# The down projection of an expert mixer: one product of 512 columns in place of two of 256

## The chip, the cores and the metric

One NeuronCore of a Trainium2 chip runs the whole program. The metric is device time in microseconds of one execution. Everything is float32; products on TensorE take pairs of rounded values (float32r), so that a product of two float32 matrices is made of three products: high x high, high x low and low x high.

## The reference, cut to what matters

The program is one layer of a streaming encoder for 256 prompt tokens (after 16 learned ones) and 64 tokens of a running stream: a mixer (RWKV-7 heads and attention heads), then an expert mixer (`_peer`). The change lies in the last part of `_peer`:

```
act = gelu(einsum('thkd,td->thk', peer_u[idx], xt))
return einsum('thk,thkd->td', gate * act, peer_v[idx])
```

with 16384 experts of one neuron each, of which every token picks 8 x 16. After it comes `h = LayerNorm(ALPHA * h + peer(h))`, ALPHA = 2 ** 0.25.

## The kernel before, in words

For the 256 prompt tokens (TM = 256) the experts are not gathered: they are all computed. An earlier stage (the up stage, up to 931 us) multiplies h with all of `peer_u`, 128 experts at a time, and leaves in W (128 partitions, NI = 128 rows of 256 tokens) the weight gate x gelu of every expert for every prompt token, which is zero for those not picked. The down stage, which the change is about, then computes for 128 items e = 0 to 127

sum over e of v[e]^T W[e], with v[e] the 128 x 1024 block of `peer_v` of item e and W[e] 128 x 256.

The result has 1024 output rows in KT = 8 tiles of 128. Tile j is collected in bank j of PSUM, in columns 0 to 255 (`PS[:, j, 0:TM]`), over all 128 items. PSUM has 8 banks of 512 columns, so the down stage holds all of them, each half used.

Per item e:
- SyncE loads v[e] (512 KB) into a ring of five buffers `vraw`, paced by `s_down`, the counter of finished items.
- ScalarE (`down`, L1106) waits until item e - 2 is done, rounds W[e] to `Wh` (L1096) and v[e + 1] to `vhi` (L1099).
- VectorE (`down`, L2209) makes the rests: `Wl` = W - Wh of item e (`down_w`, L2200) and `vlo` = vraw - vhi of item e + 1 (`down_v`, L2205). Wh and Wl have two buffers each, vhi three.
- TensorE (`down`, L1640) waits for Wl and vlo of the item and then, for each of the 8 tiles, calls `three` (L1165): products of vhi with Wh, vhi with Wl and vlo with Wh, 128 x 256 each, 24 products per item, each with its own load of weights (v is the stationary operand).

The 64 stream tokens take another way beside it, and share engines with it. Their picked rows of `peer_v` are gathered: two tokens' halves in 128 partitions, 64 gathered rows n = 0 to 63, each an indirect DMA in two halves issued by GpSimd (`row_of`, L738; it waits until the row three before has been summed, as `vr` has three buffers). VectorE adds each with its coefficient to `Ys` (`gathered`, L2214). Where in VectorE's order of items each sum stands is written out: one at every second item in the loop from item 20 to 109, and the last twelve (n = 52 to 63) at the items of G_LAST, that is 110, 111, 112, 114, 115, 116, 118, 119, 120, 122, 123 and 124. GpSimd's own order is a list of gathered rows in batches (`BATCH`), among them gathers of the activations (`act_of`, L734, batches of five in the loop and six at its end) and, after rows 3, 11, ..., 59, one of eight adds (L764) that make `H1s` = H1h + H1l, the h to be added at the end.

With item 127 TensorE adds Ys, tile by tile, into columns 256 to 319 of each bank (L1651). VectorE then makes `XF[:, k] = ALPHA * H1s[:, k] + PS[:, k, 0:320]` (L2261) as each tile is done (`s_fin`), having waited for all eight adds of `H1s` (L2258). The last layer norm follows.

All waits are semaphores that are written out by hand; every engine works through its instructions in the order in which they are written. L1689 is the helper of most two-input instructions of VectorE, L788 that of ScalarE's.

Of the kernel before, what the change touches and what calls it, by code (L numbers as in the profile page):

```python
# [19 lines left out]
ALU = mybir.AluOpType  # L20
ACT = mybir.ActivationFunctionType
AX_X = mybir.AxisListType.X
F32 = mybir.dt.float32
# [4 lines left out]
P = 128  # L28
# [38 lines left out]
G_FIRST = (9, 10, 12, 14, 16, 18, 19)  # L67
G_LAST = (110, 111, 112, 114, 115, 116, 118, 119, 120, 122, 123, 124)
G0 = len(G_FIRST)
PART = 5  # L70
BATCH = [0, *range(G0, G0 + NB * DGATH + 1, PART), HD - 6, HD]
assert G0 + NB * DGATH + len(G_LAST) == HD
# [124 lines left out]
def build(nc, xT, cols, wbig, wf, w2a2, g2, keysT, ckT, cv, clf, s0T, uT, vE,  # L197
          yT, wkvo, ko, vpo, vso, lfo, sho):
    ctx = ExitStack()
    with ctx:  # L200
# [21 lines left out]
        def sem(name):  # L222
            return ctx.enter_context(nc.semaphore(name))
# [24 lines left out]
        oh = at("oh", [P, OH_SLOTS, 2, NK], hole_at)  # L248
        assert hole_at + OH_SLOTS * 2 * NK * 4 <= TAIL
        wsplit = Region(pairs_at, SBUF_END)  # L250
        Wh = [wsplit.put(f"Wh{i}", [P, TM], F32R) for i in range(2)]
        Wl = [wsplit.put(f"Wl{i}", [P, TM], F32R) for i in range(2)]


        W = at("W", [P, NI, TM], BASE)
# [208 lines left out]
        s_row = s_x  # L464
        X_DONE, GELUS_OUT = 16, 16 + 16 * NI // 4
        s_vr, s_acts = [sem(f"s_vr{i}") for i in range(VRING)], sem("s_acts")
        s_early = s_raw[0:len(EARLY)]
        EARLY_IN = [16 * sum(raw_slot(i) == q for i in range(N_ITEMS)) + 16 for q in range(len(EARLY))]
        s_ys, s_coef = sem("s_ys"), sem("s_coef")
# [19 lines left out]

        def head(h):  # L490
            return h // 2, HD * (h % 2)

        def v_home(e):

# [125 lines left out]
        def _(pool):  # L620
# [117 lines left out]
            def row_of(n):  # L738
                if n >= VRING:
                    pool.wait_ge(s_ys, n)  # L740
                else:
                    pool.wait_ge(s_down, EARLY[0] + n + 1)
                for x in range(2):
                    nc.gpsimd.indirect_dma_start(vr[n % VRING][:, 512 * x:512 * x + 512], None, vE.rearrange("a p c -> (a p) c"),  # L744
                                                 bass.IndirectOffsetOnAxis(vix[x][:, n:n + 1], 0)).then_inc(s_vr[n % VRING], 16)
# [5 lines left out]
            nc.gpsimd.sem_inc(s_rconst, 1)  # L751
            for x in range(4):
                pool.wait_ge(s_row[x], GELUS_OUT)
            for n in range(BATCH[1]):
                act_of(n)
            pool.wait_ge(s_down, 1)
            nc.gpsimd.memset(ones2[:], 1.0 / D).then_inc(s_onesg, 1)
            for b in range(len(BATCH) - 1):
                coming = list(range(BATCH[b + 1], BATCH[b + 2])) if b + 2 < len(BATCH) else []
                for n in range(BATCH[b], BATCH[b + 1]):  # L760
                    row_of(n)
                    if n % KT == 3:
                        k = n // KT
                        nc.gpsimd.tensor_tensor(H1s[:, k, :], H1h[:, k, :].bitcast(F32), H1l[:, k, :].bitcast(F32),  # L764
                                                ALU.add).then_inc(s_h1s, 1)
                    if n == BATCH[b] and coming:
                        pool.wait_ge(s_acts, 16 * BATCH[b + 1])
                    for _ in range(2 if len(coming) > BATCH[b + 1] - n else 1):
                        if coming:
                            act_of(coming.pop(0))  # L770
            for k in range(1, 4):
                pool.wait_ge(s_xf, k + 1)
                if k > 1:
                    pool.wait_ge(s_xs4, k - 1)
                nc.gpsimd.tensor_tensor(XS4[:], XF[:, 0, :] if k == 1 else XS4[:], XF[:, k, :], ALU.add).then_inc(s_xs4, 1)
# [3 lines left out]
        def _(act):  # L779
# [7 lines left out]
            def A(out, in_, f, **kw):  # L787
                return nc.scalar.activation(out, in_, f, **kw)  # L788
# [305 lines left out]
                up_rest(k, direct=(False,) * RIT)  # L1094

            def down_w(e, s):  # L1096
                A(Wh[s][:], W[:, bass.ds(e, 1), :].rearrange("p a t -> p (a t)"), ACT.Copy).then_inc(s_wh, 1)

            def down_v(x, k=0):  # L1099
                if x in EARLY:  # L1100
# [32 lines left out]
                    down(DFROM + x, k)  # L1133
            for e in range(DEND, NI):
                down(e)
            act.wait_ge(s_onesg, 2)
            act.wait_ge(s_down, NI // 2)
            own(A(SDF[:, 0:1], ones2[:, 0:1], ACT.Sqrt))
# [8 lines left out]
        def _(pe):  # L1147
# [492 lines left out]
            def down(x, k=0, start=False, stop=False):  # L1640
                e = k * DPER + x
                pe.wait_ge(s_wl, e + 1)
                pe.wait_ge(s_vlo, e + 1)
                hi_, lo_ = vhi[x % HIR], vlo[v_home(x)]
                for j in range(KT):
                    if start and j < 4:
                        pe.wait_ge(s_gm, NI - E0 - 3 + j)
                    cols_ = slice(P * j, P * j + P)
                    ins = three(PS[:, j, 0:TM], hi_[:, cols_], lo_[:, cols_], Wh[x % 2][:], Wl[x % 2][:], start, stop)
                    if stop:  # L1650
                        mm(PS[:, j, TM:TQ], Ys[:, cols_], fold[:], start=True, stop=True).then_inc(s_fin, 1)  # L1651
                if not stop:
                    ins.then_inc(s_down, 1)
# [25 lines left out]
        def _(dve):  # L1679
# [8 lines left out]
            def tt(out, a, b, op):  # L1688
                return v.tensor_tensor(out, a, b, op)  # L1689
# [509 lines left out]
                step_of(i, i)  # L2199
            def down_w(e, s):  # L2200
                dve.wait_ge(s_wh, e + 1)
                tt(Wl[s][:], W[:, bass.ds(e, 1), :].rearrange("p a t -> p (a t)"), Wh[s][:].bitcast(F32),
                   ALU.subtract).then_inc(s_wl, 1)

            def down_v(x, k=0):  # L2205
# [49 lines left out]
                    gathered(HD - len(G_LAST) + G_LAST.index(e))  # L2255


            dve.wait_ge(s_h1s, KT)  # L2258
            for k in range(KT):
                dve.wait_ge(s_fin, k + 1)  # L2260
                v.scalar_tensor_tensor(XF[:, k, :], H1s[:, k, :], ALPHA, PS[:, k, 0:TQ], ALU.mult, ALU.add).then_inc(s_xf, 1)  # L2261
# [80 lines left out]
```

## Time and profile before

| | us |
|---|---|
| median of 3 runs | 1320.34 |
| lowest and highest | 1318.03, 1320.76 |
| the profiled execution, its own time | 1318.53 |
| its span | 1316.70 |
| down stage, first product to last fold | 931.8 to 1298.9 |

The profile is of one execution. Its span reaches from the first to the last instruction; the 1.83 us between span and time lie around it. Starts are in us from the start of the span. A matmul's duration is modelled (products overlap), so the pace of TensorE is read from the starts of successive products. "Idle before" and "<-" say how long an engine stood idle ahead of an instruction, and which other ended the wait. PEld is TensorE's row of weight loads.

### The profile page before, as it was taken

The page shows a single profiled execution, that of the slowest core. Times are in us where ns is not written, and L with a number is a line of the kernel's source. Part 1 is how long each engine was busy: PE and PEld are TensorE (multiplying, and loading weights), DVE is VectorE, ACT ScalarE, POOL GpSimd, SP SyncE. Part 2 cuts the span into 40 slices and gives each one's busy share as a digit, 9 for nine tenths or more (in the row PEclk, how much of TensorE's full clock was granted, in tenths as well). Part 3 has the DMA queues.
Part 4 walks back from the last instruction along what each step waited for, and adds up shares of the span by engine and source line. Part 5 has one row for each costly group of instructions (what it writes and reads, how often), then busy time and mean ns, then how long its engine had stood idle before and what let it go on. Part 6 is the DMA issues. An engine that isn't in the chain of part 4 may idle for free.

```text
span 1316.7 us, 32800 instructions
## 1 busy us (share of the span) xinstructions
PE 1275.3 (97%) x11218; PEld 1210.3 (92%) x11218; DVE 978.2 (74%) x2116; ACT 647.5 (49%) x1454; POOL 708.9 (54%) x871
## 2 busy tenths in 40 slices
PE   8999999989999999999999999999999999999996
PEld 5977797879899999999999999999999999999995
DVE  6447778775599999578888888811587778777886
ACT  4656544322444566654444444455554444444443
POOL 6000011420554989876666666678666555555670
PEclk8999999999999999999999999999999999999998
DMA  4362220003341555554445444467498898888882
GB/s 144 119 167 63 72 80 3 3 3 121 112 145 37 143 152 145 153 152 127 127 126 127 126 127 126 128 200 208 134 299 286 274 287 275 276 283 272 278 304 73
DMA packets 113978, 206.73 MB, mean 157 GB/s; under 512 B 30394, under 2 KB 31946, under 8 KB 113706
## 3 DMA queue, kind: packets, MB, share of 16 engines
q1 hardware_dynamic: 83178, 167.83, 42.1%
q0 software_dynamic: 12288, 33.60, 7.7%
q10 hardware_dynamic: 18432, 4.20, 1.5%
q8 instruction: 54, 0.88, 0.3%
q14 instruction: 26, 0.21, 0.1%
HBM read 198.38 MB, written 7.17 MB: 156 GB/s over the span
## 4 chain that ended last, share of the span: by engine, by line
PE 80%; POOL 7%; DVE 5%; issue 4%; ACT 2%; DMA 1%; POOLq 0%; SPq 0%; DVEq 0%; ACTq 0%
PE PS L1167 21%; PE PS L1169 21%; PE PS L1168 21%; POOL hlo L706 6%; PE PS L1604 4%; PE PS L1263 1%; POOL vr L744 1%; PE PS L1447 1%; PE PS L1449 1%; PE PS L1432 1%; PE PS L1174 1%; PE PS L1162 1%; DMA wraw<-in_wbig 1%; DVE wlo L1689 1%; DVE XF L1689 0%
## 5 line engine op out<-in xcount | busy, mean ns | idle before, releaser
L706 POOL TENSOR_TENSOR hlo<-hraw,hhiq 128x256 fp32r<-128x256 f32 x512 | 393.8, 780 | 136.0 <-ACT hhiq L788 132.6
L1167 PE MATMUL PS<-H1h,hhiq 128*128 128x320 f32 x1024 | 338.6, 331 | 4.6 <-POOL hlo L706 4.2
L788 ACT ACTIVATE hhiq<-hraw 128x256 fp32r<-128x256 f32 x508 | 210.8, 418 | 235.3 <-PE PS L1169 185.7
L1169 PE MATMUL PS<-H1h,hlo 128*128 128x320 f32 x1024 | 315.7, 308 | 0.0
L1168 PE MATMUL PS<-H1l,hhiq 128*128 128x320 f32 x1024 | 315.4, 308 | 0.0
L1167 PE MATMUL PS<-Wh,vhi 128*128 128x256 f32 x1024 | 289.2, 282 | 1.1 <-DVE Wl L1689 1.1
L1169 PE MATMUL PS<-Wh,vlo 128*128 128x256 f32 x1024 | 287.9, 281 | 0.0
L1168 PE MATMUL PS<-Wl,vhi 128*128 128x256 f32 x1024 | 287.7, 281 | 0.0
L1167 PEld LDWEIGHTS PS<-H1h,hhiq 128*128 128x128 f32 x1024 | 193.3, 189 | 9.8 <-POOL hlo L706 5.7
L744 POOL DMA_INDIRECT vr<-in_vE,vix x128 | 139.8, 1093 | 113.1 <-DVE Ys L2217 85.2
L1167 PEld LDWEIGHTS PS<-Wh,vhi 128*128 128x128 f32 x1024 | 193.8, 189 | 1.9 <-DVE Wl L1689 1.7
L1169 PEld LDWEIGHTS PS<-Wh,vlo 128*128 128x128 f32 x1024 | 193.6, 189 | 0.0
L1168 PEld LDWEIGHTS PS<-Wl,vhi 128*128 128x128 f32 x1024 | 193.3, 189 | 0.0
L1168 PEld LDWEIGHTS PS<-H1l,hhiq 128*128 128x128 f32 x1024 | 193.2, 189 | 0.0
L1169 PEld LDWEIGHTS PS<-H1h,hlo 128*128 128x128 f32 x1024 | 192.2, 188 | 0.0
L1689 DVE TENSOR_TENSOR vlo<-vraw,vhi 128x1024 fp32r<-128x1024 f32 x128 | 159.3, 1245 | 27.7 <-ACT vhi L788 24.3
L788 ACT ACTIVATE Wh<-W 128x256 fp32r (+1 forms) x128 | 53.5, 418 | 184.8 <-PE PS L1169 184.8
L2148 DVE TENSOR_SCALAR oh<-iotak,pair 128x128 f32<-128x128 f32 x256 | 101.8, 398 | 46.7 <-PE PS L1604 38.8
L788 ACT ACTIVATE vhi<-vraw 128x1024 fp32r<-128x1024 f32 x128 | 133.9, 1046 | 1.7 <-DMA vraw<-in_vE 1.1
L1689 DVE TENSOR_TENSOR W<-PS,W 128x256 f32 (+3 forms) x148 | 78.2, 529 | 61.8 <-ACT gd L788 57.9
L2149 DVE TENSOR_SCALAR oh<-iotak,pair,pairg 128x128 f32<-128x128 f32 x256 | 114.9, 449 | 0.0
L1604 PE MATMUL PS<-oh 128*128 128x128 f32 x512 | 98.2, 274 | 0.0
(352 smaller groups left out, 2235.9 us busy)
## 6 DMA issues: line engine op xcount, KB each, us to landing
hraw<-in_uT SPq DMA_DIRECT2D x256, 256.0 KB, 2.7
vraw<-in_vE SPq DMA_DIRECT2D x128, 512.0 KB, 4.4
wraw<-in_wbig SPq DMA_DIRECT2D x50, 512.0 KB, 3.7
gsc<-gd ACTq DMA_DIRECT2D x128, 32.0 KB, 2.6
vr<-in_vE,vix POOLq DMA_INDIRECT x128, 5.1
xin<-in_xT SPq DMA_DIRECT2D x4, 336.0 KB, 3.9
out_yT<-XF SPq DMA_DIRECT2D x8, 160.0 KB
ckx<-in_ckT SPq DMA_DIRECT2D x2, 512.0 KB, 8.0
```

The lines of the kernel that those rows point to most:

```text
L706: nc.gpsimd.tensor_tensor(hlo[q // 2 % 4][:, cols_], hraw[q // 2 % 4][:, cols_], hhiq[q % 4][:].bitcast(F32), ALU.subtract).then_inc(s_hlo ...
L744: nc.gpsimd.indirect_dma_start(vr[n % VRING][:, 512 * x:512 * x + 512], None, vE.rearrange("a p c -> (a p) c"), bass.IndirectOffsetOnAxis( ...
L788: return nc.scalar.activation(out, in_, f, **kw)
L1162: ins = mm(PS[:, VAR_BANK, 0:S.shape[2]], c1[:], S[:, k, :], start=(k == 0), stop=(k == PAIRS[n][-1]))
L1167: mm(out, whi_, xhi, start=start, stop=False)
L1168: mm(out, whi_, xlo, start=False, stop=False)
L1169: return mm(out, wlo_, xhi, start=False, stop=stop)
L1174: mm(PS[:, bank, 0:P], ones[:], ones[:], start=True, stop=True)
L1604: ins = mm(PS[:, 4 + slot % 4, P * x:P * x + P], oh[:, o_, 0, :], oh[:, o_, 1, :], start=True, stop=True)
L1689: return v.tensor_tensor(out, a, b, op)
L2148: v.tensor_scalar(oh[:, o_, 0, :], iotak[:], pair1[:, t], None, ALU.is_equal)
L2149: ins = v.tensor_scalar(oh[:, o_, 1, :], iotak[:], pair2[:, t], pairg[:, t], ALU.is_equal, ALU.mult)
```

## The change

`Wh` and `Wl` of one slot become the two halves of one buffer `Whl` of 512 columns. For a tile that is "joined", TensorE makes one product of vhi with Whl, 512 columns wide, into the whole bank, and one of vlo with Wh into its first half: two products, and two loads of weights, in place of three. The sum of high x low is so collected apart, in columns 256 to 511 of the bank. As those columns are wanted for Ys at the end, the joining stops before: tile j is joined in items 0 to 117 + j (JOINED = 128 - 3 - 8 = 117). During item 118 + j ScalarE copies the whole bank j, times 1/ALPHA, into two rows of W that are no longer needed (rows 64 + 2j and 65 + 2j), and TensorE, which waits for that copy ahead of tile j of that item, starts the bank anew and goes on with three products per tile up to item 127. GpSimd adds the two copied halves to H1s, sixteen adds of 128 x 256 in all: those of tiles 0, 1 and 2 behind the issue of gathered rows 61, 62 and 63, the others after its last row; the second add of a tile waits for the first. VectorE's first instruction at the end waits for all 24 adds (8 of H1s and these 16). Three semaphores of earlier stages are used again (`s_clf` as `s_apart`, `s_small` as `s_cross`), both at 16 by then.

```diff
@@ -67,6 +67,8 @@
 G_FIRST = (9, 10, 12, 14, 16, 18, 19)
 G_LAST = (110, 111, 112, 114, 115, 116, 118, 119, 120, 122, 123, 124)
 G0 = len(G_FIRST)
+PARTS = NI // 2
+JOINED = NI - 3 - KT
 PART = 5
 BATCH = [0, *range(G0, G0 + NB * DGATH + 1, PART), HD - 6, HD]
 assert G0 + NB * DGATH + len(G_LAST) == HD
@@ -248,8 +250,8 @@
         oh = at("oh", [P, OH_SLOTS, 2, NK], hole_at)
         assert hole_at + OH_SLOTS * 2 * NK * 4 <= TAIL
         wsplit = Region(pairs_at, SBUF_END)
-        Wh = [wsplit.put(f"Wh{i}", [P, TM], F32R) for i in range(2)]
-        Wl = [wsplit.put(f"Wl{i}", [P, TM], F32R) for i in range(2)]
+        Whl = [wsplit.put(f"Whl{i}", [P, 2 * TM], F32R) for i in range(2)]
+        Wh, Wl = [x[:, 0:TM] for x in Whl], [x[:, TM:2 * TM] for x in Whl]
 
 
         W = at("W", [P, NI, TM], BASE)
@@ -464,6 +466,8 @@
         s_row = s_x
         X_DONE, GELUS_OUT = 16, 16 + 16 * NI // 4
         s_vr, s_acts = [sem(f"s_vr{i}") for i in range(VRING)], sem("s_acts")
+        s_apart, s_cross = s_clf, s_small
+        CLF_IN = SMALL_IN = 16
         s_early = s_raw[0:len(EARLY)]
         EARLY_IN = [16 * sum(raw_slot(i) == q for i in range(N_ITEMS)) + 16 for q in range(len(EARLY))]
         s_ys, s_coef = sem("s_ys"), sem("s_coef")
@@ -489,6 +493,9 @@
 
         def head(h):
             return h // 2, HD * (h % 2)
+
+        def part(j):
+            return W[:, PARTS + 2 * j:PARTS + 2 * j + 2, :].rearrange("p a t -> p (a t)")
 
         def v_home(e):
 
@@ -751,6 +758,16 @@
             nc.gpsimd.sem_inc(s_rconst, 1)
             for x in range(4):
                 pool.wait_ge(s_row[x], GELUS_OUT)
+            def add_parts(j):
+                pool.wait_ge(s_cross, SMALL_IN + j + 1)
+                if j == 0:
+                    pool.wait_ge(s_h1s, KT)
+                for x in range(2):
+                    nc.gpsimd.tensor_tensor(H1s[:, j, 0:TM], H1s[:, j, 0:TM], W[:, PARTS + 2 * j + x, :],
+                                            ALU.add).then_inc(s_h1s, 1)
+                    if x == 0:
+                        pool.wait_ge(s_h1s, KT + 2 * j + 1)
+
             for n in range(BATCH[1]):
                 act_of(n)
             pool.wait_ge(s_down, 1)
@@ -759,6 +776,8 @@
                 coming = list(range(BATCH[b + 1], BATCH[b + 2])) if b + 2 < len(BATCH) else []
                 for n in range(BATCH[b], BATCH[b + 1]):
                     row_of(n)
+                    if n >= HD - 3:
+                        add_parts(n - HD + 3)
                     if n % KT == 3:
                         k = n // KT
                         nc.gpsimd.tensor_tensor(H1s[:, k, :], H1h[:, k, :].bitcast(F32), H1l[:, k, :].bitcast(F32),
@@ -768,6 +787,8 @@
                     for _ in range(2 if len(coming) > BATCH[b + 1] - n else 1):
                         if coming:
                             act_of(coming.pop(0))
+            for j in range(3, KT):
+                add_parts(j)
             for k in range(1, 4):
                 pool.wait_ge(s_xf, k + 1)
                 if k > 1:
@@ -1094,7 +1115,7 @@
                 up_rest(k, direct=(False,) * RIT)
 
             def down_w(e, s):
-                A(Wh[s][:], W[:, bass.ds(e, 1), :].rearrange("p a t -> p (a t)"), ACT.Copy).then_inc(s_wh, 1)
+                A(Wh[s], W[:, bass.ds(e, 1), :].rearrange("p a t -> p (a t)"), ACT.Copy).then_inc(s_wh, 1)
 
             def down_v(x, k=0):
                 if x in EARLY:
@@ -1133,6 +1154,13 @@
                     down(DFROM + x, k)
             for e in range(DEND, NI):
                 down(e)
+                j = e - JOINED - 1
+                if 0 <= j < KT:
+                    if j < KT - 1:
+                        act.wait_ge(s_apart, CLF_IN + j + 1)
+                    else:
+                        act.wait_ge(s_down, e)
+                    A(part(j), PS[:, j, :], ACT.Copy, scale=1.0 / ALPHA).then_inc(s_cross, 1)
             act.wait_ge(s_onesg, 2)
             act.wait_ge(s_down, NI // 2)
             own(A(SDF[:, 0:1], ones2[:, 0:1], ACT.Sqrt))
@@ -1646,7 +1674,19 @@
                     if start and j < 4:
                         pe.wait_ge(s_gm, NI - E0 - 3 + j)
                     cols_ = slice(P * j, P * j + P)
-                    ins = three(PS[:, j, 0:TM], hi_[:, cols_], lo_[:, cols_], Wh[x % 2][:], Wl[x % 2][:], start, stop)
+                    if start:
+                        mm(PS[:, j, :], hi_[:, cols_], Whl[x % 2][:], start=True, stop=False)
+                        ins = mm(PS[:, j, 0:TM], lo_[:, cols_], Wh[x % 2], start=False, stop=False)
+                    elif x <= JOINED + j:
+                        mm(PS[:, j, 0:TM], lo_[:, cols_], Wh[x % 2], start=False, stop=False)
+                        ins = mm(PS[:, j, :], hi_[:, cols_], Whl[x % 2][:], start=False, stop=x == JOINED + j)
+                        if x == JOINED + j and j < KT - 1:
+                            ins.then_inc(s_apart, 1)
+                    else:
+                        if x == JOINED + j + 1:
+                            pe.wait_ge(s_cross, SMALL_IN + j + 1)
+                        ins = three(PS[:, j, 0:TM], hi_[:, cols_], lo_[:, cols_], Wh[x % 2], Wl[x % 2],
+                                    x == JOINED + j + 1, stop)
                     if stop:
                         mm(PS[:, j, TM:TQ], Ys[:, cols_], fold[:], start=True, stop=True).then_inc(s_fin, 1)
                 if not stop:
@@ -2199,7 +2239,7 @@
                 step_of(i, i)
             def down_w(e, s):
                 dve.wait_ge(s_wh, e + 1)
-                tt(Wl[s][:], W[:, bass.ds(e, 1), :].rearrange("p a t -> p (a t)"), Wh[s][:].bitcast(F32),
+                tt(Wl[s], W[:, bass.ds(e, 1), :].rearrange("p a t -> p (a t)"), Wh[s].bitcast(F32),
                    ALU.subtract).then_inc(s_wl, 1)
 
             def down_v(x, k=0):
@@ -2255,7 +2295,7 @@
                     gathered(HD - len(G_LAST) + G_LAST.index(e))
 
 
-            dve.wait_ge(s_h1s, KT)
+            dve.wait_ge(s_h1s, 3 * KT)
             for k in range(KT):
                 dve.wait_ge(s_fin, k + 1)
                 v.scalar_tensor_tensor(XF[:, k, :], H1s[:, k, :], ALPHA, PS[:, k, 0:TQ], ALU.mult, ALU.add).then_inc(s_xf, 1)
```

## Rows read from the trace of the kernel before

**Rows 1.** page, part 1: engine, busy us, share of the span, instructions

```profile
PE 1275.3 (97%) x11218; PEld 1210.3 (92%) x11218; DVE 978.2 (74%) x2116; ACT 647.5 (49%) x1454; POOL 708.9 (54%) x871
```

**Rows 2.** stretches, down stage: busy us (instructions) by engine, PEclk, DMA share, GB/s

```profile
931.80:1298.90 367.10, 365.96 (x3087) 365.15 (x3087) 289.88 (x337) 175.32 (x256) 216.16 (x205) 1.00 0.82 265
```

**Rows 3.** timeline of TensorE: first products of items 48, 56, 57, 63, 64

```profile
1068.43 0.29 PE L1167 MATMUL PS<-Wh,vhi 128*128 128x256 f32 x1
...
1091.06 0.28 PE L1167 MATMUL PS<-Wh,vhi 128*128 128x256 f32 x1
...
1093.94 0.28 PE L1167 MATMUL PS<-Wh,vhi 128*128 128x256 f32 x1
...
1111.01 0.29 PE L1167 MATMUL PS<-Wh,vhi 128*128 128x256 f32 x1
...
1113.75 0.28 PE L1167 MATMUL PS<-Wh,vhi 128*128 128x256 f32 x1
```

**Rows 4.** waits of TensorE, 1240 to 1300 us: total, times, longest

```profile
PE PS L1167 <- DVE Wl L1689: 1.1, 3, 0.5
```

**Rows 5.** timeline of TensorE in the V projection, products of 512 columns

```profile
33.70 0.39 PE L1286 MATMUL PS<-whi,hTh 128*128 128x512 f32 x1
...
35.80 0.39 PE L1286 MATMUL PS<-whi,hTh 128*128 128x512 f32 x1
...
37.18 0.86 PE L1290 MATMUL PS<-whi,hTl 128*128 128x512 f32 x3
...
41.37 0.86 PE L1290 MATMUL PS<-whi,hTl 128*128 128x512 f32 x3
```

**Rows 6.** costliest groups, ScalarE: copies of 512 columns from PSUM

```profile
L788 ACT ACTIVATE X<-PS 128x512 f32<-128x512 f32 x6 | 3.6, 595 | 3.6 <-PE PS L1459 3.6
```

**Rows 7.** timelines of ScalarE (vhi of item 119) and TensorE (item 118)

```profile
1265.51 1.04 ACT L788 ACTIVATE vhi<-vraw 128x1024 fp32r<-128x1024 f32 x1
...
1268.61 0.28 PE L1167 MATMUL PS<-Wh,vhi 128*128 128x256 f32 x1
```

**Rows 8.** GpSimd: a group of 900 to 1280 us; its timeline's end

```profile
L706 POOL TENSOR_TENSOR hlo<-hraw,hhiq 128x256 fp32r<-128x256 f32 x34 | 24.5, 738 | 5.9 <-ACT hhiq L788 5.6
...
1297.41 1.88 POOL L775 TENSOR_TENSOR XS<-XS,XF 128x320 f32<-128x320 f32 x2
```

**Rows 9.** timeline of GpSimd: issues of gathered rows 62 and 63

```profile
1276.21 1.67 POOL L744 DMA_INDIRECT vr<-in_vE,vix  x1 [0.31 <-issue]
...
1281.13 1.23 POOL L744 DMA_INDIRECT vr<-in_vE,vix  x1 [0.30 <-issue]
```

**Rows 10.** timelines of VectorE (row 63, Wl of 125) and TensorE (item 125)

```profile
1286.71 1.29 DVE L2217 SCALAR_TENSOR_TENSOR Ys<-vr,coef,Ys 128x1024 f32<-128x1024 f32 x1 [0.41 <-DMA vr<-in_vE,vix]
...
1287.91 0.42 DVE L1689 TENSOR_TENSOR Wl<-W,Wh 128x256 fp32r<-128x256 f32 x1
...
1288.85 0.28 PE L1167 MATMUL PS<-Wh,vhi 128*128 128x256 f32 x1
```

**Rows 11.** lines H1s and vlo (min/median/max ns); VectorE and GpSimd beside adds

```profile
L764 POOL TENSOR_TENSOR H1s<-H1h,H1l x8: 877/887/900, 962.6 to 1267.6; 128x320 f32<-128x320 f32 x8
...
L1689 DVE TENSOR_TENSOR vlo<-vraw,vhi x128: 1210/1225/2565, 926.0 to 1290.4; 128x1024 fp32r<-128x1024 f32 x128
...
962.09 2.51 DVE L1689 TENSOR_TENSOR vlo<-vraw,vhi 128x1024 fp32r<-128x1024 f32 x1
...
1001.08 1.24 DVE L1689 TENSOR_TENSOR Wl<-W,Wh 128x256 fp32r<-128x256 f32 x1 [0.76 <-ACT Wh L788]
...
1001.15 0.88 POOL L764 TENSOR_TENSOR H1s<-H1h,H1l 128x320 f32<-128x320 f32 x1
...
1228.21 1.26 DVE L1689 TENSOR_TENSOR Wl<-W,Wh 128x256 fp32r<-128x256 f32 x1 [0.76 <-ACT Wh L788]
```

## The prediction, made before the change was run

> **What bounds the kernel now.** I read the busy times of the page first. TensorE is busy 97% of the span and its weight loads 92% [rows 1]; what matters is which of the two sets the pace in the stage that changes. So next the view by stretches, for the down stage alone: it lasts 367.1 us, the matmul row is busy 365.96 us and the load row 365.15 us, at a granted clock of 1.00 (the 2.4 GHz level) throughout; VectorE is at 79%, ScalarE 48%, GpSimd 59%, the DMA engines 82% [rows 2]. A busy matmul row is modelled, so the true pace is read from starts, in order of time. Fifteen items of v, 360 products of 256 columns, lie between 1068.43 and 1111.01 us: 118.3 ns a product, 2.84 us an item. The quickest item of such fifteen takes 2.74 us (114.2 ns a product), the slowest 2.88 us (120.0 ns) [rows 3]. No wait shows in between, so in the body of the stage TensorE itself is the limit. Near its end it is not: between 1240 and 1300 us TensorE waits three times for VectorE's Wl [rows 4], and behind VectorE stands GpSimd, which issues the last gathered rows one straight after the other.
>
> **The products.** The change takes 3 products of 256 columns per tile of v (354.9 ns by the pace above) and makes them one of 512 and one of 256. The columns streamed are the same 768; one weight load in three goes. The down stage shows no product of 512 columns, but the V projection does, of the same type and with its own load each: 33 of them from 33.70 to 41.37 us, 232.4 ns each; a short group of six, from 35.80 to 37.18, takes 230 ns each [rows 5]. For the other end I take twice the slowest 256, 240 ns. I take the nearest rows: 232.4 + 118.3 = 350.7 ns, 4.2 ns less per tile. 512 columns cost almost exactly twice 256, so the pace goes by columns and a load is nearly hidden. The ends: 230 + 114.2 = 344.2 ns (10.7 less) and 240 + 120 = 360 ns (5.1 more). Tile j is joined in items 0 to 117+j: 8 x 118 + 28 = 972 tiles of 1024. That is 4.1 us gained, 10.4 at best, 5.0 lost at worst. In items 110 to 124, 92 of these tiles, GpSimd and VectorE set the pace, so about 0.4 us of it is lost: **3.7 us gained**.
>
> **What costs nothing.** Eight ScalarE copies of 512 columns out of PSUM, 0.6 us each [rows 6]: ScalarE is half idle. The copy of tile 0 can start when ScalarE ends vhi at 1266.55, and ends near 1267.2; TensorE, whose every later product stands behind its new wait, comes to that tile at 1268.61 [rows 7]. The copy of tile 7 is the tightest: it starts with item 125, needs 0.6 us, and TensorE comes to tile 7 about 2.5 us into it. Uncovered, each would cost TensorE up to 0.6 us; late copies push Wh of the next item back by some tenths first. The queue of SyncE is paced by the same counter as before. Fewer instructions on TensorE gain nothing, as it was never short of them. The last step on VectorE now waits for 24 instead of 8 adds of GpSimd; what covers that are items 126 and 127.
>
> **The adds on GpSimd.** Sixteen new adds of 128x256, two inputs from SBUF. The nearest row is its subtraction of that shape, 738 ns; two dependent adds of 128x320 take 1.88 us where one takes 0.89, so a hand-over is some 0.1 us [rows 8, 11]. With two hand-overs and the start of the next issue a pair is an estimated 1.8 us. Two things follow.
> First, pairs 0 and 1 stand in GpSimd's queue ahead of the issues of gathered rows 62 and 63. There GpSimd has no slack: four issues, of rows 62 and 63, follow each other from 1276.21 to 1282.36 us with only 0.3 us between them [rows 9]. So row 62 goes out 1.8 us late and row 63 3.6 us. VectorE already waits 0.41 us for row 63 to land, and behind that sum on VectorE is Wl of item 125, done at 1288.33 when TensorE needs it at 1288.85 [rows 10]. 3.6 less 0.5 of slack: **3.1 us lost**.
> Second, adds and VectorE's instructions with two SBUF inputs exclude each other. The trace has eight GpSimd adds of 128x320 in this stage, 0.89 us each, and each one stood in VectorE's way: beside six of them a Wl (the first at 1001.08, the last at 1228.21) took 1.2 to 1.3 us instead of 0.42, beside two a vlo took 2.5 instead of 1.23, so 0.8 or 1.3 us per add [rows 10, 11]. Sixteen adds are at most 16 x 1.3 = 21 us, at least nothing, if they all fall into idle time of VectorE. From row 63's landing VectorE has six instructions left that TensorE needs (Ys, Wl 125, vlo 126, Wl 126, vlo 127, Wl 127), and GpSimd has most of pairs 2 to 7 ready. If they alternate, two adds stand ahead of Wl 125 (1.6 us), items 126 and 127 get 0.2 us longer each (two VectorE instructions, 1.5 us, and two adds, 1.5 us, against an item of 2.81), and the adds of pairs 0 and 1 wait for VectorE in their turn, some 0.3 us each, which makes row 63 later by 1.2: **3.2 us lost**.
> What the Trainium skill says of this, in "SBUF — State Buffer", section Who interferes with whom, is that whoever starts first has the shared port pair for its whole instruction and the other blocks. By that rule an add that comes second would wait and VectorE lose little, so that only the first cost stayed (the time of rival 2). The row differs: Wl had started 0.07 us before the add and still ended 0.29 us after it, and the add took its usual 0.88 [rows 11]. I go by the row.
>
> **The sum.** -3.7 + 3.1 + 3.2 = +2.6 us. The profiled execution took 1318.53 us (span 1316.70), 1.8 under the median 1320.34 of the runs. On the profiled one it gives 1321.1, on the median **1322.9 us**. 0.2% of it, about what a measurement of this kernel tells from no change, is 2.6 us: the forecast lies on that edge.
>
> **Rivals.**
> 1. *The wide product relieves TensorE (faster).* Place: every joined tile. If the pair runs at the quickest pace of the rows, 10.4 us are gained (10.0 ahead of the end), and with the end at +6.3 the time is 1316.6. It decides once a tile gains over (6.3 + 2.6) / 972 = 9.2 ns. For it: one item in fifteen differs from the others only in its v buffers and runs at 114.2, so loads matter somewhat. Against: 512 columns with one load each are no quicker per column. In "Perfetto Trace Analysis" of the Trainium skill, section Identifying the Most-Contended Engine, the busy share of the loads, not of the matmuls, is what tells TensorE's headroom; by it loads at 99% of the stage are the limit and two thirds of them would take two thirds of the time, 237 ns a tile. The rows forbid that: 512 columns alone take 230. So this end is 344.
> 2. *The adds miss VectorE (no change).* Only the lateness of row 63 stays: 1320.34 - 3.7 + 3.1 = 1319.7. For it: VectorE is idle while it waits for row 63. Against: eight of eight adds met it.
> 3. *GpSimd goes first throughout (slower).* Pairs 2 to 7 run in series, 12 x 0.88 = 10.6 us, and VectorE gets in only behind them: about 7 instead of 3.2 us lost, 1326.7.
> 4. *The pair takes as long as the three (slower).* No gain, the end at +6.3: 1326.6; at 360 ns a tile 5.0 more, 1331.6.
>
> **How the numbers follow.** Chances: forecast 0.35, rivals 0.17, 0.23, 0.17 and 0.08. The forecast splits about evenly between slower and same, being on the edge; rival 1 gives most of its part to faster, rival 2 some 0.06 to faster and the rest to same; 3 and 4 are slower. That is faster 0.20, same 0.33, slower 0.47. The range: from under rival 1 with half of its gain beyond the edge, 1315, to above rivals 3 and 4, 1329.5. Slower and same hold most; the forecast's own range is 1320 to 1326.
>
> **What would show it.** Right: starts of the pair 351 ns apart; item 117 beginning some 3.5 us earlier than now; row 63's last issue 3.6 or more us later against item 117; Wl and vlo of 1.2 to 2 us beside adds; TensorE waiting several us for Wl of items 124 to 126; VectorE not waiting for adds at the end. Wrong: pairs at 345 ns or less, Wl and vlo of usual length in the last ten items, or a wait of TensorE for a copy.

## The result, and the profile after

The changed kernel took 1317.84 us (median of 22 runs, 1311.66 to 1324.89), the kernel before, run beside it, 1321.49 us (22 runs, 1318.03 to 1326.73). The ratio is 0.9969, interval 0.9955 to 0.9983: by it **faster by 4.1 us (2.2 to 5.9)**. The forecast was +2.6 us, 1322.9, and most likely slower: the sign was wrong, and the time is 5.1 us under the forecast. It lies inside the stated range and near that of rival 1, a quicker TensorE (1316.6); that is luck, as what rival 1 supposes did not happen.

The profiled execution took 1311.66 us, the quickest of the 22; the experiments add three more profiles. The busy times of its page (PE is TensorE, PEld its weight loads, DVE VectorE, ACT ScalarE, POOL GpSimd; busy us, share of the span, instructions):

```profile
PE 1271.2 (97%) x10246; PEld 1163.4 (89%) x10246; DVE 985.4 (75%) x2116; ACT 651.6 (50%) x1462; POOL 720.5 (55%) x887
```

The stretch of its down stage: length, then busy us and instructions of TensorE, its loads, VectorE, ScalarE and GpSimd, then granted clock, DMA share, GB/s:

```profile
928.81:1292.33 363.52, 361.99 (x2116) 318.31 (x2114) 295.42 (x337) 179.91 (x264) 226.62 (x220) 1.00 0.81 268
```

Against [rows 1, 2]: 972 products fewer, the stage 3.6 us shorter at the same granted clock of 1.00 (2.9 in the mean of four profiles of each kernel), and GpSimd 10.5 us busier. The loads of the stage fell from 365.15 us to 318.31, by an eighth, and the stage by a hundredth: as forecast, the loads were not what it waited for.

The timeline of TensorE in the same profile: two items fifteen apart (first two lines), then the products of three tiles one after the other:

```profile
1064.06 0.28 PE L1681 MATMUL PS<-Whl,vlo 128*128 128x256 f32 x1
...
1106.13 0.28 PE L1681 MATMUL PS<-Whl,vlo 128*128 128x256 f32 x1
...
1079.87 0.28 PE L1681 MATMUL PS<-Whl,vlo 128*128 128x256 f32 x1
1079.98 0.39 PE L1682 MATMUL PS<-Whl,vhi 128*128 128x512 f32 x1
1080.21 0.28 PE L1681 MATMUL PS<-Whl,vlo 128*128 128x256 f32 x1
1080.33 0.39 PE L1682 MATMUL PS<-Whl,vhi 128*128 128x512 f32 x1
1080.56 0.28 PE L1681 MATMUL PS<-Whl,vlo 128*128 128x256 f32 x1
```

Fifteen items, 120 tiles, take 1106.13 - 1064.06 = 42.07 us where [rows 3] has 42.58: 350.6 ns a tile, 4.2 less. The pair was forecast at 350.7. A product of 512 columns takes 0.23 us from its start to the next, one of 256 columns 0.11 to 0.12.

The end of the stage, first by GpSimd's timeline: the issues of gathered rows 61 to 63, the adds of pairs 0 and 1 between them, and the other twelve adds.

```profile
1262.46 0.94 POOL L751 DMA_INDIRECT vr<-in_vE,vix  x1 [0.72 <-DVE Ys L2257]
1263.70 0.94 POOL L751 DMA_INDIRECT vr<-in_vE,vix  x1 [0.30 <-issue]
1264.66 1.79 POOL L766 TENSOR_TENSOR H1s<-H1s,W 128x256 f32<-128x256 f32 x2
1266.59 1.77 POOL L751 DMA_INDIRECT vr<-in_vE,vix  x1
1268.67 1.20 POOL L751 DMA_INDIRECT vr<-in_vE,vix  x1 [0.30 <-issue]
1269.89 1.80 POOL L766 TENSOR_TENSOR H1s<-H1s,W 128x256 f32<-128x256 f32 x2
1271.84 1.78 POOL L751 DMA_INDIRECT vr<-in_vE,vix  x1
1273.92 1.21 POOL L751 DMA_INDIRECT vr<-in_vE,vix  x1 [0.30 <-issue]
1275.14 14.32 POOL L766 TENSOR_TENSOR H1s<-H1s,W 128x256 f32<-128x256 f32 x12
```

A pair ahead of an issue is 1.8 us, as estimated. VectorE beside these adds, from its timeline:

```profile
1262.11 0.42 DVE L1729 TENSOR_TENSOR Whl<-W,Whl 128x256 fp32r<-128x256 f32 x1
...
1264.88 0.96 DVE L1729 TENSOR_TENSOR Whl<-W,Whl 128x256 fp32r<-128x256 f32 x1
1265.77 1.75 DVE L1729 TENSOR_TENSOR vlo<-vraw,vhi 128x1024 fp32r<-128x1024 f32 x1
...
1279.62 1.75 DVE L2257 SCALAR_TENSOR_TENSOR Ys<-vr,coef,Ys 128x1024 f32<-128x1024 f32 x1
1281.29 0.94 DVE L1729 TENSOR_TENSOR Whl<-W,Whl 128x256 fp32r<-128x256 f32 x1
1282.15 1.76 DVE L1729 TENSOR_TENSOR vlo<-vraw,vhi 128x1024 fp32r<-128x1024 f32 x1
```

Wl (the program now calls it Whl) takes 0.96 us instead of 0.42 beside an add, vlo and Ys 1.75 instead of 1.22 and 1.28: each is some 0.5 us longer, and the adds lie one between each two of them. And TensorE, which is what counts: its waits, and VectorE's at the last step, from item 110 to the end of the stage (columns: us in total, times, the longest).

```profile
DVE XF L2301 <- POOL H1s L766: 2.1, 1, 2.1
PE PS L1195 <- DVE Whl L1729: 1.4, 2, 1.1
```

In this profile TensorE waits in items 120, 123 and 124; in [rows 4] it waited in items 112, 116 and 120. In these two profiles it waits about as long as before, only later.

### The profile page after: what moved, and what is told of

It reads as the page before. It is cut to its first block, busy times and chain, and to the rows that moved or that the text cites. A ratio compares the mean times of both kernels' runs of the same rounds, so it can differ in the third digit from the quotient of the medians.

```text
span 1309.9 us, 30881 instructions
## 1 busy us (share of the span) xinstructions
PE 1271.2 (97%) x10246; PEld 1163.4 (89%) x10246; DVE 985.4 (75%) x2116; ACT 651.6 (50%) x1462; POOL 720.5 (55%) x887
## 4 chain that ended last, share of the span: by engine, by line
PE 81%; DVE 6%; POOL 6%; issue 4%; ACT 2%; DMA 1%; POOLq 0%; SPq 0%; DVEq 0%; ACTq 0%
PE PS L1682 15%; PE PS L1195 14%; PE PS L1197 13%; PE PS L1196 13%; PE PS L1681 8%; POOL hlo L713 5%; PE PS L1632 4%; PE PS L1291 1%; DVE Ys L2257 1%; PE PS L1475 1%; PE PS L1477 1%; PE PS L1460 1%; POOL vr L751 1%; PE PS L1202 1%; PE PS L1190 1%
## 5 line engine op out<-in xcount | busy, mean ns | idle before, releaser
L1682 PE MATMUL PS<-Whl,vhi 128*128 128x512 f32 x964 | 338.4, 394 | 0.0
L1681 PE MATMUL PS<-Whl,vlo 128*128 128x256 f32 x964 | 271.3, 281 | 0.1
L1682 PEld LDWEIGHTS PS<-Whl,vhi 128*128 128x128 f32 x964 | 181.2, 188 | 41.5
L751 POOL DMA_INDIRECT vr<-in_vE,vix x128 | 134.1, 1048 | 111.8 <-DVE Ys L2257 84.8
L1681 PEld LDWEIGHTS PS<-Whl,vlo 128*128 128x128 f32 x964 | 181.6, 188 | 0.5 <-DVE Whl L1729 0.4
L809 ACT ACTIVATE Whl<-W 128x256 fp32r (+1 forms) x128 | 53.5, 418 | 172.7 <-PE PS L1682 169.1
L1729 DVE TENSOR_TENSOR Whl<-W,Whl 128x256 fp32r<-128x256 f32 x128 | 62.9, 491 | 38.4 <-ACT Whl L809 38.4
L691 POOL COPY shs<-pb 128x2 f32<-128x2 f32 x14 | 4.5, 318 | 150.9 <-ACT pb L809 150.9
```

The source lines that it names most:

```text
L1681: mm(PS[:, j, 0:TM], lo_[:, cols_], Wh[x % 2], start=False, stop=False)
L1682: ins = mm(PS[:, j, :], hi_[:, cols_], Whl[x % 2][:], start=False, stop=x == JOINED + j)
```

## The experiments

**How the profiles are compared.** Three starts are read from each trace: of item 0, of item 110, and of the last product of the stage. The table has the lengths between them, in us, and the wait of TensorE from item 110 on. That wait is the length from item 110 to the last product, less what the same items take without a wait:

- 52.15 us in a kernel with joined products. This is the length in e2, where TensorE waits for nothing.
- 52.52 us in a kernel with separate products: 4.24 us for the last item, and 48.28 us for items 80 to 96, the same pattern thirty items earlier and without a wait. In e1, worked out in the same way, it is 52.62.

| kernel, profile | item 0 to 110 | 110 to the last product | of it waits | last product to the end |
|---|---|---|---|---|
| before | 312.56 | 54.46 | 1.94 | 17.95 |
| before (e4) | 312.55 | 55.83 | 3.31 | 17.96 |
| before (e9) | 312.50 | 56.29 | 3.77 | 17.95 |
| before (e11) | 312.50 | 54.90 | 2.38 | 17.96 |
| changed | 309.16 | 54.36 | 2.21 | 17.62 |
| changed (e7) | 309.48 | 56.60 | 4.45 | 18.88 |
| changed (e10) | 308.78 | 56.85 | 4.70 | 18.86 |
| changed (e12) | 308.78 | 56.04 | 3.89 | 17.63 |
| e1, separate products | 313.19 | 58.88 | 6.26 | 17.63 |
| e2, no adds | 309.07 | 52.15 | 0 | 17.93 |
| e3, adds late | 308.80 | 55.25 | 3.10 | 17.62 |
| e5, fills | 309.13 | 54.85 | 2.70 | 17.62 |
| e6, nudge | 312.50 | 53.92 | 1.40 | 17.97 |
| e8, parts early | 311.76 | 64.89 | - | 17.63 |

The runs of one kernel differ by some 4 to 7 us either way, and most of that lies ahead of the stage, in code that both share: in the four profiles of before item 0 starts at 931.78, 939.53, 935.97 and 929.98 us. So ratios come from many runs, and stage lengths from the profiles.

**e1: the wide product undone, all else kept.** In place of the product of 512 columns, two of 256 into the two halves of the bank; copies, adds and waits stay.

```diff
-  ins = mm(PS[:, j, :], hi_[:, cols_], Whl[x % 2][:], start=False, stop=x == JOINED + j)
+  mm(PS[:, j, 0:TM], hi_[:, cols_], Wh[x % 2], start=False, stop=False)
+  ins = mm(PS[:, j, TM:2 * TM], hi_[:, cols_], Wl[x % 2], start=False, stop=x == JOINED + j)
```

> The changed kernel, but the product of 512 columns is made as two of 256 (vhi with Wh into columns 0 to 255, vhi with Wl into columns 256 to 511); sums kept apart, copies, waits and adds at the end as in the changed kernel. Theory A (the whole gain is the pace of the pair, 350.8 instead of 355 ns per joined tile): items of 2.84 us again, item 0 to item 110 some 3.6 us longer than in the changed kernel (309.2 us there), and no gain on the kernel before: 0 to 2 us slower than it. Theory B (the gain comes from the separate columns or from the end, not from the wide product): items of 2.81 us, time as the changed kernel, 4 us under the kernel before.

Measured: ratio to before 1.0009 (0.9987 to 1.003), 1325.33 us. Items 0 to 110 take 313.19 us: the gain is gone, so it is the wide product's. The end waits 6.26 us, and the waits of that stretch show where:

```profile
ACT Whl L809 <- PE PS L1197: 5.5, 1, 5.5
...
DVE Ys L2258 <- DMA vr<-in_vE,vix: 4.1, 3, 2.4
...
PE PS L1195 <- DVE Whl L1730: 4.1, 2, 2.7
```

TensorE waits for Wl, and VectorE ahead of it for gathered rows that land late: the chain of the prediction. Its size is not the forecast one: 6.26 us is the whole wait, 3.4 more than the mean of four profiles of the kernel before (2.85), where the prediction put 6.3 on top. It is one profile, so the size is rough.

**e2: no adds.** The joined sums are copied out, but the kernel leaves out their adding to H1s, and the wait for it.

```diff
   row_of(n)
-  if n >= HD - 3:
-      add_parts(n - HD + 3)
...
-  for j in range(3, KT):
-      add_parts(j)
...
-  dve.wait_ge(s_h1s, 3 * KT)
+  dve.wait_ge(s_h1s, KT)
```

> The changed kernel without GpSimd's sixteen adds and without the wait for them; the copies of ScalarE and TensorE's waits for them stay. It leaves out the adding of the joined sums to H1s. The prediction's price of the end: 6.3 us less than the changed kernel, which would be 10 under the kernel before. Theory A (in the changed kernel the end costs only what its last items show, 2.2 us of waits of TensorE, 1.4 of it ahead of item 125): the waits ahead of items 121 to 126 vanish, Wl, vlo and Ys have their usual lengths of 0.42, 1.22 and 1.28 us, and the time is about 2 us less than the changed kernel's, 6 under the kernel before.

Measured: ratio 0.9958 (0.9937 to 0.9979), 1314.89 us. The stretch of its down stage, in the columns given above:

```profile
934.67:1295.89 361.22, 361.20 (x2116) 318.18 (x2114) 289.07 (x337) 179.93 (x264) 215.23 (x205) 1.00 0.82 269
```

TensorE is busy for 361.20 of 361.22 us, and the view of its waits has no line. So not only do the adds' waits go: the 1.9 to 3.8 us that the kernel before waits in its own end are gone as well in this profile. The prediction's sum has no such term. By time, leaving out the adds brings 0.9969 to 0.9958, some 1.5 us; the 6.3 us of the prediction would have brought it to 0.992, below this interval.

**e3: all adds behind row 63.**

```diff
   row_of(n)
-  if n >= HD - 3:
-      add_parts(n - HD + 3)
...
-  for j in range(3, KT):
+  for j in range(KT):
       add_parts(j)
```

> The changed kernel with all sixteen adds behind the issue of gathered row 63, instead of pairs 0, 1 and 2 behind rows 61, 62 and 63. Prediction's first cost (pairs 0 and 1 make row 63 3.6 us late, 3.1 us lost): row 63 out 3.6 us earlier against item 110, time 3 us less than the changed kernel. Theory A (GpSimd comes to row 62 early enough here that little of this reaches TensorE): row 63 earlier by 3 to 4 us, the wait ahead of item 125 shorter by at most 1.4 us, but sixteen adds in a row end some 2 us later than now, so that VectorE's first instruction at the end waits for them: within 2 us of the changed kernel, either way.

Measured: ratio 0.9981 (0.9958 to 1.0003), 1318.41 us: no better than the changed kernel. The last issue of row 63 and the adds behind it, in GpSimd's timeline:

```profile
1272.33 0.95 POOL L751 DMA_INDIRECT vr<-in_vE,vix  x1 [0.30 <-issue]
1273.30 20.09 POOL L766 TENSOR_TENSOR H1s<-H1s,W 128x256 f32<-128x256 f32 x16
```

The wait that is left to TensorE from item 110 on:

```profile
PE PS L1193 <- DVE Whl L1727: 2.3, 2, 1.2
```

Row 63 goes out 31.32 us after the start of item 110 instead of 35.95 (changed kernel), and TensorE still loses 3.10 us, now to the sixteen adds that stand between VectorE's instructions. The 3.1 us that the prediction has for late rows would have brought the ratio to 0.9946, below this interval: the two costs, as it has them, do not seem to add up. That the other one fills the place is read from one profile.

**e5: fills in place of the adds.** GpSimd writes zeros of 128x768 into a spare region; nothing of SBUF is read, and the kernel leaves out the adding of the joined sums.

```diff
-  nc.gpsimd.tensor_tensor(H1s[:, j, 0:TM], H1s[:, j, 0:TM], W[:, PARTS + 2 * j + x, :],
-                          ALU.add).then_inc(s_h1s, 1)
+  nc.gpsimd.memset(W[:, 40 + 3 * (j % 2):43 + 3 * (j % 2), :].rearrange("p a t -> p (a t)"), 0.0).then_inc(s_h1s, 1)
```

> The changed kernel with each of GpSimd's sixteen adds replaced by a fill of 128x768 in rows of W that are no longer used: GpSimd writes and reads nothing, in the same place of its queue and for a similar time. It leaves out the adding of the joined sums. Theory P (what the adds cost is that an add and VectorE's instructions with two SBUF inputs exclude each other): Wl, vlo and Ys keep 0.42, 1.22 and 1.28 us beside the fills, TensorE's waits in items 120 to 126 are under 0.7 us in all, item 110 to the last product takes 52.2 to 52.8 us as without adds (52.15) and not 54.4. Theory Q (they cost by standing ahead of rows 62 and 63): row 63 out at 36 us after item 110 as now, and the wait of 1.4 us ahead of item 125 stays.

Measured: ratio 0.9957 (0.994 to 0.9975), 1316.59 us. GpSimd's timeline (an issue of row 61, pair 0, and the last twelve fills):

```profile
1274.20 2.36 POOL L751 DMA_INDIRECT vr<-in_vE,vix  x1 [0.30 <-issue]
1276.57 1.55 POOL L766 MEMSET W<- 128x768 f32 x2
...
1285.19 8.94 POOL L766 MEMSET W<- 128x768 f32 x12
```

VectorE's timeline beside those twelve:

```profile
1291.00 0.42 DVE L1728 TENSOR_TENSOR Whl<-W,Whl 128x256 fp32r<-128x256 f32 x1
1291.33 1.22 DVE L1728 TENSOR_TENSOR vlo<-vraw,vhi 128x1024 fp32r<-128x1024 f32 x1
```

Beside work that only writes, Wl and vlo keep their 0.42 and 1.22 us. The Trainium skill says in "SBUF — State Buffer", section Who interferes with whom, that a VectorE instruction with two inputs from SBUF stands against a GpSimd instruction that reads SBUF and not against one that only writes it; these rows agree. TensorE's wait was still 2.70 us in this profile, so the expected fall to under 0.7 did not come. Some 0.9 of it, in item 120, is not the fills' doing: it hangs on row 60, which was issued at 1269.28 and 1271.36 us, ahead of the first fill at 1276.57. The rest, some 1.8 us, follows late rows alone. By time the fills and no adds at all can't be told apart.

**e6: one meeting of GpSimd and VectorE, in the kernel before.** At the first issue of gathered row 54 (counted from the first issue on; the expectation below calls it row 52) the kernel before shows in each of its four profiles an issue of 2.02 or 2.03 us that starts 0.01 to 0.02 us after a vlo. GpSimd's, then VectorE's timeline in e9 (the kernel before):

```profile
1247.28 2.02 POOL L744 DMA_INDIRECT vr<-in_vE,vix  x1 [2.26 <-DVE Ys L2217]
...
1247.27 1.22 DVE L1689 TENSOR_TENSOR vlo<-vraw,vhi 128x1024 fp32r<-128x1024 f32 x1
```

The same two in the changed kernel's first profile:

```profile
1236.74 0.94 POOL L751 DMA_INDIRECT vr<-in_vE,vix  x1 [2.16 <-DVE Ys L2257]
...
1236.76 1.24 DVE L1729 TENSOR_TENSOR vlo<-vraw,vhi 128x1024 fp32r<-128x1024 f32 x1
```

In the changed kernel the same issue comes 0.01 to 0.03 us before vlo and takes 0.94 to 0.95, in all four of its profiles. e6 is the kernel before with a small fill on VectorE between Wl and vlo, once:

```diff
   down_w(x, s)
+  if x == DEND and isinstance(k, int):
+      v.memset(W[:, 40, :], 0.0)
   down_v(x, k)
```

> The kernel before with one more instruction on VectorE, a fill of 128x256 of 0.2 to 0.3 us between Wl and vlo in its work of item 110. In the kernel before, vlo there starts 0.01 us ahead of the first issue of gathered row 52, and the issue takes 2.02 us instead of 0.95. Theory R (the waits of the kernel before in items 112 to 120, 2.0 and 3.4 us in two executions, hang on that one meeting, and the changed kernel is rid of them as its issue comes first): the issue takes 0.95 us, rows 52 to 61 go out some 1 to 3 us earlier, the waits fall to under 0.7 us, item 110 to the last product takes 52.7 to 53.2 us instead of 54.5 or 55.8, and the time is 2 to 3 us less. Theory S (they come from the pace of rows against items as such): waits of 2 us and more stay.

Measured: ratio 0.9995 (0.9976 to 1.0015). GpSimd's timeline (first issue of row 54, second of row 55) and VectorE's:

```profile
1248.44 0.94 POOL L744 DMA_INDIRECT vr<-in_vE,vix  x1 [2.27 <-DVE Ys L2219]
...
1253.84 2.37 POOL L744 DMA_INDIRECT vr<-in_vE,vix  x1 [0.30 <-issue]
...
1248.51 0.27 DVE L2212 MEMSET W<- 128x256 f32 x1
1248.70 1.16 DVE L1689 TENSOR_TENSOR vlo<-vraw,vhi 128x1024 fp32r<-128x1024 f32 x1
```

The issue of row 54 is short again, but the second one of row 55 now takes 2.37 us, where the kernel before has 0.98. The issue of row 57 ends 15.0 us after the start of item 110, as in the kernel before (15.0 to 16.3), and not after 13.4 to 13.6 as in the changed one. So the fill put one meeting in the place of another, and the 1.40 us of waits that are left, nearly all in item 116, do not tell what the meeting costs.

**e8: the parts added 34 items earlier.** Joined products end at item 83 + j, the adds stand behind rows 44 to 51, the eight adds that make H1s are moved ahead of them, and the loop's last turn is written out on TensorE and ScalarE.

```diff
-PARTS = NI // 2
-JOINED = NI - 3 - KT
+PARTS = NI // 4
+JOINED = 83
...
-  if n >= HD - 3:
-      add_parts(n - HD + 3)
+  if 44 <= n < 44 + KT:
+      add_parts(n - 44)
```

> The changed kernel with the joining stopped at items 83 to 90 instead of 117 to 124, the adds behind gathered rows 44 to 51, where GpSimd mostly waits for VectorE, and the eight adds of H1s moved ahead of them; the last turn of the loop is written out on ScalarE and TensorE for that. 272 tiles fewer are joined, 272 x 4.15 ns = 1.1 us. Theory A: Wl and vlo beside adds are longer by some 0.5 us but VectorE has room, no wait of TensorE over 0.3 us in items 84 to 109, waits at the end as without adds, none to 0.7 us: 1 us less than the changed kernel, 5 under the kernel before. Rival: the rows of the end meet VectorE as in the kernel before, with waits of 2 to 3 us: 1 to 2 us more than the changed kernel.

Measured: ratio 1.0043 (1.0025 to 1.0061), 1328.61 us, slower, and by more than either expectation has. GpSimd's timeline behind two of these rows:

```profile
1231.55 2.69 POOL L766 TENSOR_TENSOR H1s<-H1s,W 128x256 f32<-128x256 f32 x2
1234.39 0.96 POOL L742 DMA_INDIRECT acts<-gsc,aix  x1
1235.65 0.95 POOL L751 DMA_INDIRECT vr<-in_vE,vix  x1 [0.30 <-issue]
1236.91 1.38 POOL L751 DMA_INDIRECT vr<-in_vE,vix  x1 [0.30 <-issue]
1238.30 2.68 POOL L766 TENSOR_TENSOR H1s<-H1s,W 128x256 f32<-128x256 f32 x2
```

The waits of TensorE over the whole stage:

```profile
PE PS L1193 <- DVE Whl L1727: 10.2, 5, 4.1
```

Here a pair takes up to 2.7 us, and the delay is handed on from row to row to the end: GpSimd has no more room beside the rows of the loop than beside the last three.

**e4, e7, e9 to e12: both kernels again, three more profiles of each, unchanged.** They were made to see whether the waits of before and the price of the adds are the same in every execution.

> The kernel before, for a second profile. Theory A1 (TensorE's waits of 0.62, 0.70 and 0.31 us ahead of items 113, 117 and 121 belong to the kernel before: GpSimd's issues of rows 52 to 61 run 3.5 us behind those of the changed kernel): the same waits and the same issues again, within 0.5 us. Theory A2 (they come from how the issues happened to fall beside VectorE's instructions in that one execution): other waits, 0 to 2 us in all, and rows 60 and 61 issued up to 3 us earlier against item 110.

> The changed kernel, for a second profile. Theory A: item 0 to item 110 in 308.8 to 309.2 us, and the end as in the first, 54.4 us within 0.5, with no wait of TensorE in items 112 to 119. If the end is a matter of how GpSimd and VectorE happen to meet: other waits, 1 to 4 us in all.

> The kernel before, for a third profile (item 110 to the last product took 54.46 and 55.83 us in the first two). Theory T (the end of either kernel is a chain of GpSimd's issues and VectorE's sums that waits for itself, and what it costs varies from one execution to the next by some 2 us): between 53 and 57 us, with waits of TensorE of 1.5 to 4 us in items 112 to 121 and none after item 122; item 0 to 110 in 312.5 us within 0.1.

> The changed kernel, for a third profile (item 110 to the last product took 54.36 and 56.60 us in the first two). Theory T: between 53.5 and 57 us, waits of TensorE under 0.5 us in items 112 to 119 and 2 to 4.5 us in items 120 to 126; item 0 to 110 in 309.1 us within 0.4. The prediction's price of the end, 6.3 us more than the kernel before: 61 us.

> The kernel before, for a fourth profile. Theory T: as the third. With four of each, the mean of the end of the changed kernel is within 2 us of that of the kernel before.

> The changed kernel, for a fourth profile. Theory T: as the third. The two stretches together, item 0 to the last product, are 2 to 4 us shorter in the mean of four than those of the kernel before.

Measured: 1327.67, 1324.51 and 1317.12 us for the kernel before, 1322.81, 1321.1 and 1318.17 for the changed one; the stretches are in the table. Items 0 to 110 hardly vary: 312.50 to 312.56, and 308.78 to 309.48. The end varies by 1.8 us in the kernel before and by 2.5 in the changed one, so the expectation of e7 that it repeats within 0.5 us failed, and that of e10, waits under 0.5 us in items 112 to 119, as well: items 110 to 117 of e10 and e12 hold a wait of 1.0 us, all of it ahead of the first add. Means of four: items 0 to 110, 312.53 and 309.05; waits, 2.85 and 3.81; from the last product to the end, 17.96 and 18.25. In e7 and e10 the adds themselves end too late. VectorE's wait at the last step in e7 (2.5 us in the kernel before, where it waits for TensorE):

```profile
DVE XF L2301 <- POOL H1s L766: 3.7, 1, 3.7
```

## Why the prediction missed

**The pace: right.** 350.6 ns a tile against 350.7. The 880 tiles of items 0 to 109 gain 880 x 4.2 = 3.7 us; e10 and e12 show 312.53 - 308.78 = 3.75. In the first profile and e7 short waits on the way take 0.4 and 0.7 us of it. e1 shows that this gain is the wide product's. Rival 1 (TensorE relieved, 344 ns) and rival 4 (no gain) are out. The gain also holds in the end stretch: 52.52 - 52.15 = 0.4 us, which I had written off because others set the pace there.

**What was costed at nothing: right, but for one.** The copies cost TensorE no visible wait, and ScalarE is at 179.91 of 363.52 us. The one is the wait for 24 adds. The sign named for it, VectorE not waiting for adds, missed in all four profiles (2.1, 3.7, 3.6 and 2.1 us), but in two of them items 126 and 127 cover it: in the first, VectorE starts 0.6 us later against the last product than before and then catches up, as its first steps stand ready. In e7 and e10 the time from the last product to the end is 0.9 us longer than before. In the other two it is 0.3 shorter, which is not explained.

**Rows 62 and 63 late: right in size, priced against the wrong ground.** The adds are 1.8 us a pair. From the start of item 117, row 63's last issue comes 18.4 us later instead of 13.6 (means of four), 4.8 later, where 3.6 and 1.2 were forecast. But item 117 itself comes 5.5 us earlier into the stage (329.2 instead of 334.7 us), and not the 3.5 that the pace gives, since the kernel before waits some 2 us in items 110 to 116 and the changed one 0.5. Row 63 thus goes out 0.7 us earlier into the stage than before.

**The step that failed** is the sum's last: "-3.7 + 3.1 + 3.2". It put 6.3 us for the adds on top of the end of the kernel before as it stood. Two things in it were wrong.

First, that end already held waits of the same chain, GpSimd's issues and VectorE's sums, which [rows 4] shows as 1.1 us and which by the lengths of the items are 1.94, in other executions up to 3.77. I counted them as staying. Most of them go, and ahead of any add: against items 80 to 87, the same pattern thirty items earlier, items 110 to 117 take 1.50, 1.85, 3.77 and 2.29 us longer in the four profiles of the kernel before, and 0.00, 0.16, 0.96 and 1.00 in those of the changed kernel, whose first add starts in item 119 or 120.

Second, the adds were priced too high. From item 118 on the changed kernel waits 2.21, 4.29, 3.74 and 2.89 us, 3.3 in the mean, where 6.3 was forecast and where the kernel before waits 0.5. (The 1.5 us that the forecast has there for Wl and vlo is 1.64 by their rows, which makes it 0.1 us an item too low, not too high.) So the end changed by 3.81 - 2.85 = +1.0 us, not by +6.3. With the pace of items 0 to 110 (-3.5), the 0.4 above and +0.3 from the last product to the end, the four profiles of each give -3.5 - 0.4 + 1.0 + 0.3 = -2.6 us, inside the measured -5.9 to -2.2.

The rows show one reason for the lower price: the adds alternate with VectorE at 0.5 us for each of its instructions, and not 0.8 to 1.3 for each add [rows 11]. A second is likely but not shown: the late rows and the turns with VectorE may cost less together than the sum of two terms. Late rows alone gave some 1.8 us (e5), the turns alone 3.10 (e3), both together 3.3; the first two are one profile each, and executions of one kernel differ by 2 us. The prediction set one row [rows 11] against the rule of the Trainium skill, "SBUF — State Buffer", section Who interferes with whom, that the order of issue decides who blocks. With sixteen adds the rows show both sides blocked in turn, the add as well (0.73 us alone, up to 1.73 behind a vlo), which agrees with the rule better than the single row did. That the first has the ports for its whole instruction, as the prediction put it, the Trainium skill states there for VectorE's two-port modes. Rival 2 (the adds miss VectorE) and rival 3 (GpSimd first throughout) are not what the timelines show: from the first pair on VectorE meets adds, and gets in between each two.

**What stays open:** why the waits ahead of item 118 go. The quicker pace is not needed for it: e1 has the pace of the kernel before, and its items 110 to 117 take only 0.10 us longer than 80 to 87. What e1 shares with the changed kernel is the short first issue of row 54, in GpSimd's timeline of e1:

```profile
1251.15 0.95 POOL L751 DMA_INDIRECT vr<-in_vE,vix  x1 [2.27 <-DVE Ys L2258]
```

Its issue of row 57 ends 13.5 us after the start of item 110, as early as in the changed kernel. So the place of the issues beside vlo, shifted by some 0.03 us, is the likely cause. It is not shown, as e6 only moved the meeting, and it is not all, as e10 and e12 still wait 1.0 us there with the same short issue. Where the 2 us between executions of one kernel come from is open as well. That e1's end costs more (6.26) than the changed kernel's ever did is one profile, and not explained.

## What to carry to other kernels

Before a new cost is put on a chain that is tight near the end, ask what that chain already costs there: measure the end of the kernel before with the waits taken out, by item lengths and in several executions, since the change may remove those waits and so pay for the new work. Here they went even where the pace stayed as it was (e1). Two costs that delay the same instruction through two ways need not add up. The wide product in place of two narrow ones gained here what the columns' own pace says, no more, and the busy share of the loads (365.15 of 367.10 us) told nothing of it.

## What the runs showed of the hardware that was not expected

The first issue of gathered row 54 takes 0.94 to 0.95 us where it starts 0.01 to 0.03 us before a vlo (the changed kernel) and 2.02 to 2.03 us where it starts 0.01 to 0.02 us after (the kernel before); each kernel repeats its own length there in four profiles of four. A GpSimd add of 128x256 takes 0.73 us at the quickest and up to 1.73 where it stands behind a vlo or Ys (the line of these adds in the changed kernel, minimum, median and maximum in ns):

```profile
L766 POOL TENSOR_TENSOR H1s<-H1s,W x16: 731/906/1725, 1264.7 to 1288.7; 128x256 f32<-128x256 f32 x16
```

With both engines at work all the time they take turns, and neither is shut out: vlo and Wl go from 1.22 and 0.42 us to 1.75 and 0.95 in these rows. The item in fifteen that ran its products of 256 at 114.2 ns [rows 3] is missing in e1, whose three products stand in another order and go to two halves of the bank: the quickest of fifteen items takes 2.83 us there instead of 2.74.
